# Top-16 searches over 112 rank pairs instead of 256, and searches that read and write in place

## The chip, the cores and the metric

The kernel runs on one core of a Trainium2 chip. The metric is the time of one execution on the device, in microseconds (us). A core has TensorE (matrix products, into PSUM), VectorE (elementwise work, reductions, searches), ScalarE (activation functions, copies), GpSimd (here only the issue of indirect DMAs, the gathers) and SyncE (here only the issue of plain DMAs). All queues share 16 DMA engines.

## The reference

Two layers over 512 tokens of width 1024, all in float32. Layer 0 mixes tokens by a short gated convolution, layer 1 by forgetting attention against a K/V stream made once after layer 0. What matters here is the channel mixer of both layers, PEER: each token has 8 heads; a head scores its query against two sets of 128 sub-keys, keeps the 16 best of each, forms the 16 x 16 sums of the two, and keeps the 16 best sums. Each names one of 16384 experts.

```python
q = (ht @ w_q).reshape(t, PEER_HEADS, 2, PEER_HALF)
sub_scores = jnp.einsum('thpd,hpkd->thpk', q, sub_keys).astype(jnp.float32)
s_top, i_top = lax.top_k(sub_scores, PEER_TOPK)
cand_s = (s_top[:, :, 0, :, None] + s_top[:, :, 1, None, :]).reshape(t, PEER_HEADS, PEER_TOPK * PEER_TOPK)
cand_i = (i_top[:, :, 0, :, None] * PEER_N_KEYS + i_top[:, :, 1, None, :]).reshape(...)
best_s, best_pos = lax.top_k(cand_s, PEER_TOPK)
expert_idx = jnp.take_along_axis(cand_i, best_pos, axis=-1)
gates = jax.nn.softmax(best_s, axis=-1)
# per token: act = gelu(u[expert] . x); out = sum of gate * act * v[expert]
```

Both inputs of the sums are sorted from best to worst. A pair of ranks (a, b), counted from 0, can be among the 16 best sums only if (a+1)(b+1) is at most 16.

## The kernel before

The 512 tokens are four tiles of 128, one token per partition. In each layer tiles 0 and 1 are *gathered*: for each of the 128 (head, rank) slots of a token GpSimd fetches a row of u, then later a row of v, by an indirect DMA of 128 rows of 4 KB (`gather`, L1653 to L1659) into a ring of 8 buffers; VectorE forms the dot product (`dot`, L1369 to L1375) or adds the weighted row (`add`, L1377 to L1385). A tile has 256 such *takes*, 128 dots and then 128 adds, so a layer has 512. Tiles 2 and 3 are *dense*: all 16384 experts are computed on TensorE, from chunks of u and v (1 MB each) that SyncE streams through three buffers (`dense_acts` L669, `dense_sums` L681), and are weighted by gate matrices that are zero outside the chosen experts.

Routing is on VectorE. A tile has 16 lists of 128 scores (8 heads, two sides). `route_lists` (L1252) copies g lists into a staging buffer, lets `top16` (L1346) find the 16 best and their places, and copies both to where heads read them. `route_heads` (L1264) forms 16 x 16 sums per head, finds the 16 best with `top16`, splits each place into its two ranks by a shift (L1279) and a mask (L1280), and looks up the two key numbers by comparing ranks with 0..15 (L1284), multiplying with the numbers (L1289) and adding up (L1292). `top16` is two rounds of MAX8 (the 8 largest) and FIND_INDEX8 (their places), with a MATCH_REPLACE8 between the rounds that overwrites the first 8 by a very low value. Every step waits for the one before by a semaphore (`me.sync`).

Tile 0 is routed alone (`route`, L1327) in two loop turns with g = 4, beside TensorE's `project_rest` (L505); `add_rest` (L1231), the norm and `rest_scores` (L549) follow. Tiles 1 to 3 are routed with g = 2, in 12 *pieces* a tile: 8 of lists and 4 of heads. The order on VectorE is written out in `experts` (L1476): 18 takes; pieces of tiles 2 and 3 in turn, one take behind each; in layer 0 the 12 pieces of tile 1 with two takes ahead of each; takes up to number 192 (layer 0) or 128 (layer 1); then `window_gates` (L1441), in which VectorE, ScalarE and TensorE build the gate matrices in 32 units with one take each; then the other takes with a `weigh_chunk` (L1453) every 7 or 8 of them, and in layer 1 the pieces of tile 1, one behind every third take.

ScalarE evacuates the dense activations with a gelu (L902). Between them it computes the gelu of tile 0's dots (L948), which waits for dot 128: in layer 0 ahead of chunk 12 of 32, in layer 1 after all 32. TensorE may be 4 chunks ahead of ScalarE. Ahead of the dense stage layer 0 streams 32 chunks of adaLN weights (`ada_second`, L737) through two buffers.

## Time and profile before

| | us |
|---|---|
| median of 3 runs | 3546.79 (3542.47 to 3558.0) |
| the profiled execution | 3547.67 |
| its span | 3545.9 |
| granted TensorE clock, mean | 0.914 |
| TensorE busy (matmul) | 2965.4, 84% |
| VectorE busy | 2192.2, 62% |
| GpSimd busy | 1258.4, 35% |
| ScalarE busy | 563.0, 16% |
| moved by DMA | 991 MB, 280 GB/s over the span |

No engine is busy throughout. The chain that ended last is 48% TensorE, 22% DMA and 15% VectorE, so the stages have to be read one by one. All times below are us from the start of the span; tiles are named by the program's buffers (big, rows, hs, psum).

### The profile page before, as it was taken

Reading aid. Unit: us, or ns where it says so; the run is one execution under the profiler, and the core shown is the slowest. Engines: PE = TensorE matmul, PEld = TensorE weight load, DVE = VectorE, ACT = ScalarE, POOL = GpSimd, SP = SyncE. Lnnn points to the kernel's source line nnn. Section 1 sums busy time; section 2 is a strip of 40 time slices with the busy share of each in tenths; the row PEclk is TensorE's granted clock in tenths of the full one; section 3 lists DMA queues with packets and bytes.
Section 4 is the critical chain, followed back from the end, with each engine's and each line's share of the span. In section 5 each row is a group of like instructions: output and inputs, shape, how many; then the busy total and the mean of one; then the engine's idle time right before and its main releaser. Section 6 shows DMA issues by size and latency. Waiting matters only on the chain.

```text
span 3545.9 us, 33253 instructions
## 1 busy us (share of the span) xinstructions
PE 2965.4 (84%) x11580; PEld 2004.3 (57%) x11580; DVE 2192.2 (62%) x4190; ACT 563.0 (16%) x1340; POOL 1258.4 (35%) x1028
## 2 busy tenths in 40 slices
PE   8898884688769798899979988899956999788994
PEld 6447651477654465565446557668845456455641
DVE  0214889967897465565231223889689966765667
ACT  0101110101490000000022332111039100000000
POOL 0000311366535465444000000311663436654564
PEclk9999995698889899999999988999978999889997
DMA  8224668899859999999622114556985989999997
GB/s 323 71 80 159 240 223 303 304 405 399 323 190 373 363 411 363 364 388 389 237 90 81 36 36 143 219 204 208 413 335 186 336 295 410 402 406 383 378 409 302
DMA packets 260812, 991.36 MB, mean 280 GB/s; under 512 B 24628, under 2 KB 57652, under 8 KB 227124
## 3 DMA queue, kind: packets, MB, share of 16 engines
q0 software_dynamic: 147456, 536.94, 39.9%
q1 hardware_dynamic: 109856, 438.33, 32.8%
q10 hardware_dynamic: 3352, 14.18, 1.0%
q8 instruction: 85, 1.39, 0.2%
q14 instruction: 63, 0.52, 0.0%
HBM read 970.32 MB, written 19.04 MB: 279 GB/s over the span
## 4 chain that ended last, share of the span: by engine, by line
PE 48%; DMA 22%; DVE 15%; ACT 7%; issue 4%; POOL 3%; SPq 1%; DVEq 0%; ACTq 0%; POOLq 0%
PE psum L689 17%; PE psum L677 10%; DMA big<-in_v,idx 7%; PE psum L525 5%; DMA big<-in_u,idx 5%; PE psum L491 5%; DMA wring<-in_d 4%; POOL big L1658 3%; ACT rows L927 3%; PE psum L599 2%; DMA rows<-in_d 2%; DVE big L1374 2%; PE psum L716 2%; PE psum L572 2%; ACT rows L930 1%
## 5 line engine op out<-in xcount | busy, mean ns | idle before, releaser
L1658 POOL DMA_INDIRECT big<-in_u,idx x512 | 627.3, 1225 | 1632.0 <-DVE idx L1295 870.7
L1658 POOL DMA_INDIRECT big<-in_v,idx x512 | 630.9, 1232 | 622.0 <-DVE hs L1384 512.8
L1384 DVE SCALAR_TENSOR_TENSOR hs<-big,dots,hs 128x1024 f32<-128x1024 f32 x512 | 646.2, 1285 | 180.4 <-DMA big<-in_v,idx 179.5
L1374 DVE CUSTOM_DVE_ANT_0 big<-big,hs 128x1024 f32<-128x1024 f32 x512 | 615.8, 1225 | 186.8 <-DMA big<-in_u,idx 180.0
L677 PE MATMUL psum<-hT,wring 128*128 128x256 f32 x2720 | 611.8, 385 | 103.6 <-DMA wring<-in_d 73.2
L677 PEld LDWEIGHTS psum<-hT,wring 128*128 128x128 f32 x2720 | 525.9, 194 | 198.4 <-issue 95.7
L689 PE MATMUL psum<-wring,big 128*128 128x512 f32 x1376 | 603.7, 594 | 22.3 <-DMA wring<-in_v 20.7
L689 PEld LDWEIGHTS psum<-wring,big 128*128 128x128 f32 x1376 | 261.9, 191 | 335.0 <-issue 308.6
L677 PE MATMUL psum<-hT,rows 128*128 128x256 f32 x1376 | 314.2, 388 | 39.2 <-DMA rows<-in_d 39.2
L902 ACT ACTIVATE big<-psum 128x512 f32<-128x512 f32 x128 | 76.1, 597 | 1523.6 <-PE psum L677 1523.6
L677 PEld LDWEIGHTS psum<-hT,rows 128*128 128x128 f32 x1376 | 268.0, 195 | 88.4 <-issue 51.2
L689 PE MATMUL psum<-rows,big 128*128 128x512 f32 x672 | 295.4, 592 | 2.1 <-DVE big L1439 1.5
L716 PE MATMUL psum<-rows 128*128 128x128 f32 x1024 | 168.4, 332 | 140.6 <-ACT rows L930 128.8
L525 PE MATMUL psum<-hT,wring 128*128 128x128 f32 (+1 forms) x1024 | 236.1, 386 | 10.8 <-DMA wring<-in_wstream 7.9
L716 PEld LDWEIGHTS psum<-rows 128*128 128x128 f32 x1024 | 155.3, 239 | 153.8 <-DVE big L1439 101.7
L689 PEld LDWEIGHTS psum<-rows,big 128*128 128x128 f32 x672 | 127.5, 190 | 153.8 <-issue 151.1
L525 PEld LDWEIGHTS psum<-hT,wring 128*128 128x128 f32 x1024 | 158.1, 196 | 73.9 <-DMA wring<-in_wstream 9.0
L1461 DVE TENSOR_TENSOR big<-big 128x512 f32<-128x512 f32 x64 | 44.0, 688 | 205.3 <-ACT big L902 193.2
L491 PE MATMUL psum<-hT,wring 128*128 128x512 f32 x384 | 165.1, 592 | 0.7 <-ACT hT L823 0.7
L927 ACT ACTIVATE rows<-kc,hT 128x128 f32<-128x128 f32 x512 | 155.8, 389 | 0.0
L1571 DVE TENSOR_TENSOR psum<-psum,kc 128x128 f32<-128x128 f32 x64 | 17.5, 297 | 205.1 <-PE psum L614 205.1
L745 PE MATMUL psum<-wring,rows 128*32 128x256 f32 x512 | 60.8, 623 | 83.0 <-DMA wring<-in_wstream 83.0
(181 smaller groups left out, 2461.4 us busy)
## 6 DMA issues: line engine op xcount, KB each, us to landing
wring<-in_wstream SPq DMA_DIRECT2D x116, 1024.0 KB, 5.0
wring<-in_v SPq DMA_DIRECT2D x86, 1024.0 KB, 9.3
wring<-in_d SPq DMA_DIRECT2D x85, 1024.0 KB, 8.0
rows<-in_d SPq DMA_DIRECT2D x43, 1024.0 KB, 8.1
rows<-in_v SPq DMA_DIRECT2D x42, 1024.0 KB, 9.3
spread<-wring SPq DMA_DIRECT2D x32, 512.0 KB, 4.5
big<-spread SPq DMA_DIRECT2D x16, 1024.0 KB, 22.0
big<-in_wfirst SPq DMA_DIRECT2D x8, 1024.0 KB, 22.4
```

The lines of the kernel that those rows point to most:

```text
L491: mm = pe.matmul(ps[2 * third + jj], wring[:, n % 2, k, jj * P:(jj + 1) * P], hT[:, k, :], start=(k == 0), stop=(k == KB - 1))
L525: mm = pe.matmul(ps[c % 2][:, 0:n], wring[:, c // 2, k, c % 2 * P:(c % 2 + 1) * P], hT[:, k, rest * P:rest * P + n], start=(k == 0), stop= ...
L572: mm = pe.matmul(ps[4 * (1 - n % 2) + t][:, 0:CW], hT[:, k, t * P:(t + 1) * P], wring[:, n % 2, k, :], start=(k == 0), stop=(k == KB - 1))
L599: mm = pe.matmul(ps[0], wring[:, s, k, q * P:(q + 1) * P], (hT, hqT)[q][:, k, :], start=(k == 0), stop=(k == KB - 1))
L677: mm = pe.matmul(ps[a % 4][:, b * DT:(b + 1) * DT], d_u[p % DSLOTS][:, k, b * P:(b + 1) * P], hT[:, k, GATHERED * P:S], start=(k == 0), st ...
L689: mm = pe.matmul(ps[4 + 2 * d + half], act_s[:, act_slot(n) + b, d * P:(d + 1) * P], d_v[p % DSLOTS][:, b, half * 512:(half + 1) * 512], s ...
L716: mm = pe.matmul(ps[2 * (u % 2) + j // 4][:, j % 4 * NK:(j % 4 + 1) * NK], oh2[L][u % 2][:, j, :], ohg[u % 2][:, j, :], start=True, stop=True)
L902: act.activation(act_s[:, act_slot(n):act_slot(n) + 2, :], ps[(PAIRS * L + n) % 4].rearrange("p (b t) -> p b t", b=2), ACT.Gelu_apprx_tanh ...
L927: me(act.activation(hot[:, j, :], iota_keys, ACT.Abs, scale=-1.0, bias=sel_T[:, 1, u * U_TOK + j:u * U_TOK + j + 1]))
L1374: dve.tensor_tensor_reduce(buf, buf, hs[:, t, :], 1.0, 0.0, ALU.mult, ALU.add, dots[:, t, s:s + 1]).then_inc(g_used, 1)
L1384: dve.scalar_tensor_tensor(total, ring[:, q % RING, :], dots[:, t, s:s + 1], total, ALU.mult, ALU.add).then_inc(g_used, 1)
L1658: pool.indirect_dma_start(ring[:, q % RING, :], None, table, bass.IndirectOffsetOnAxis(ap=idx[:, t, s:s + 1], axis=0)).then_inc(g_got[q % ...
```

## The change

1. Only 112 of the 256 pairs of ranks are summed and searched: all 16 columns for the first 4 ranks of side one (64 pairs), and the first 4 columns for the other 12 ranks (48 pairs). Every pair that can be among the 16 best is in these. The sums are two additions into one row of 112.
2. The place found no longer splits by a shift and a mask alone. Places below 64 are 16 a + b, the others are 64 + 4 (a - 4) + b. Six small integer steps take the place of two: the rank of side one is found as the larger of (p >> 4) + 12 and p >> 2 and compared with 12..27 instead of 0..15, that of side two by a mask of 15 or 3.
3. Lists of tiles 1 to 3: the staging copy is gone. The first round of `top16` reads the scores themselves, MATCH_REPLACE8 writes its result into the staging buffer, and the second round reads that. Best values go straight to where heads read them, places into one buffer a tile, cast once after the last piece.
4. Heads of tiles 1 to 3: best sums go straight into bs, without a copy. Tile 0 keeps its copies.

```diff
@@ -34,6 +34,9 @@
 CW = 256
 EPS = 1e-6
 LOWEST = -3.0e38
+FULL_A, FEW_B = 4, 4
+CANDS = FULL_A * TOPK + (TOPK - FULL_A) * FEW_B
+SHIFTED = FULL_A * TOPK // FEW_B - FULL_A
 FR = 112
 
 
@@ -188,6 +191,7 @@
         ident = kc[:, K_ID:K_ID + P]
         mask = kc[:, K_MASK:K_MASK + P]
         iota = kc[:, K_IOTA:K_IOTA + TOPK]
+        iota_shifted = kc[:, K_IOTA + SHIFTED:K_IOTA + SHIFTED + TOPK]
         iota_keys = kc[:, K_IOTA:K_IOTA + NK]
         one = kc[:, K_ONE:K_ONE + 1]
 
@@ -261,8 +265,10 @@
                 n, at = g * 256, 2 * g * 256
                 def cut(a, b, **dims):
                     return mem[:, a:b].rearrange("p (l k) -> p l k", **dims) if dims else mem[:, a:b]
-                self.cand = mem[:, 0:n].rearrange("p (h a b) -> p h a b", h=g, a=TOPK)
-                self.candf = cut(0, n, l=g)
+                best = cut(0, n, l=g)
+                self.candf = best[:, :, 0:CANDS]
+                self.cand_few = best[:, :, 0:FULL_A * TOPK].rearrange("p h (a b) -> p h a b", a=FULL_A)
+                self.cand_more = best[:, :, FULL_A * TOPK:CANDS].rearrange("p h (a b) -> p h a b", b=FEW_B)
                 self.pick1, self.pick2 = cut(n, 2 * n, k=TOPK), cut(0, n, k=TOPK)
                 self.stage = cut(n, n + g * NK, l=g)
                 self.tv, self.tif = cut(at, at + 256, l=LISTS), cut(at + 256, at + 512, l=LISTS)
@@ -270,6 +276,7 @@
                 self.tv4, self.ti4 = cut(at, at + k, l=g), cut(at + k, at + 2 * k, l=g).bitcast(U32)
                 self.bv4, self.bp4 = cut(at + 2 * k, at + 3 * k, l=g), cut(at + 3 * k, at + 4 * k).bitcast(U32)
                 self.ra4, self.rb4 = cut(at + 4 * k, at + 5 * k).bitcast(U32), cut(at + 5 * k, at + 6 * k).bitcast(U32)
+                self.places = cut(2 * n + 768, 2 * n + 1024, l=LISTS).bitcast(U32) if g == 2 else None
                 self.e1, self.e2 = cut(at + 6 * k, at + 7 * k), cut(at + 7 * k, at + 8 * k)
 
         in_hs = Scratch(hs[:, 1:NT, :].rearrange("p a b -> p (a b)"), 4)
@@ -1247,7 +1254,7 @@
                 return 5 * g + 3
 
             def head_steps(g):
-                return 5 * g + 11
+                return 5 * g + 16
 
             def route_lists(L, t, i, g):
 
@@ -1255,8 +1262,18 @@
                 stage, tv, tif, tv4, ti4 = r.stage, r.tv, r.tif, r.tv4, r.ti4
                 if t != 1:
                     dve.wait_ge(s_out[L], g * i + (g + (LISTS if t else 0)))
-                me(dve.tensor_copy(stage, sc1[:, g * i:g * i + g, :] if t == 1 else sc[:, t, bass.ds(g * i, g), :]))
-                top16([stage[:, l, :] for l in range(g)], tv4, ti4)
+                if t:
+                    lists = slice(g * i, g * i + g)
+                    from_scores = sc1[:, lists, :] if t == 1 else sc[:, t, lists, :]
+                    top16([from_scores[:, l, :] for l in range(g)], [stage[:, l, :] for l in range(g)],
+                          tv[:, lists, :], r.places[:, lists, :])
+                    if lists.stop == LISTS:
+                        me(dve.tensor_copy(tif, r.places))
+                    me.sync()
+                    return
+                me(dve.tensor_copy(stage, sc[:, t, bass.ds(g * i, g), :]))
+                stages = [stage[:, l, :] for l in range(g)]
+                top16(stages, stages, tv4, ti4)
                 me(dve.tensor_copy(tv[:, bass.ds(g * i, g), :], tv4))
                 me(dve.tensor_copy(tif[:, bass.ds(g * i, g), :], ti4))
                 me.sync()
@@ -1265,23 +1282,37 @@
 
                 r, n = in_rest[t] if t else in_hs, g * TOPK
                 full = [P, g, TOPK, TOPK]
-                cand, pick1, pick2, bv4 = r.cand, r.pick1, r.pick2, r.bv4
+                pick1, pick2, bv4 = r.pick1, r.pick2, r.bv4
+                more_a, more_b = r.e1.bitcast(U32), r.e2.bitcast(U32)
                 bp4, ra4, rb4 = r.bp4, r.ra4, r.rb4
                 dense = t >= GATHERED
                 e1, e2 = ((dsel[:, t - GATHERED, c, bass.ds(n * i, n)] if dense else (r.e1, r.e2)[c]) for c in range(2))
                 by_head = r.tv.rearrange("p (h c) k -> p h c k", c=2)
                 idx_by_head = r.tif.rearrange("p (h c) k -> p h c k", c=2)
                 hh = bass.ds(g * i, g)
-                me(dve.tensor_tensor(cand, by_head[:, hh, 0, :].unsqueeze(3).to_broadcast(full),
-                                     by_head[:, hh, 1, :].unsqueeze(2).to_broadcast(full), ALU.add))
-                top16([r.candf[:, l, :] for l in range(g)], bv4, bp4.rearrange("p (l k) -> p l k", l=g))
-                me(dve.tensor_copy(bs[:, PLACE[t], hh, :], bv4))
+                for cand, rows_a, cols_b in ((r.cand_few, slice(0, FULL_A), slice(0, TOPK)),
+                                             (r.cand_more, slice(FULL_A, TOPK), slice(0, FEW_B))):
+                    part = [P, g, rows_a.stop - rows_a.start, cols_b.stop]
+                    me(dve.tensor_tensor(cand, by_head[:, hh, 0, rows_a].unsqueeze(3).to_broadcast(part),
+                                         by_head[:, hh, 1, cols_b].unsqueeze(2).to_broadcast(part), ALU.add))
+                sums = [r.candf[:, l, :] for l in range(g)]
+                top16(sums, sums, bs[:, PLACE[t], g * i:g * i + g, :] if t else bv4,
+                      bp4.rearrange("p (l k) -> p l k", l=g))
+                if t == 0:
+                    me(dve.tensor_copy(bs[:, PLACE[t], hh, :], bv4))
+                me(dve.tensor_scalar(more_a, bp4, 2, None, ALU.logical_shift_right))
                 me(dve.tensor_scalar(ra4, bp4, 4, None, ALU.logical_shift_right))
-                me(dve.tensor_scalar(rb4, bp4, TOPK - 1, None, ALU.bitwise_and))
-
-                for pick, rank in ((pick1, ra4), (pick2, rb4)):
-                    me.sync(0 if pick is pick1 else 1)
-                    me(dve.tensor_tensor(pick, iota.unsqueeze(1).to_broadcast([P, n, TOPK]),
+                me(dve.tensor_scalar(more_b, bp4, float(FULL_A * TOPK), float(TOPK - FEW_B), ALU.is_lt, ALU.mult))
+                me.sync(1)
+                me(dve.scalar_tensor_tensor(ra4, ra4, float(SHIFTED), more_a, ALU.add, ALU.max))
+                me.sync(1)
+                me(dve.tensor_scalar(more_b, more_b, float(FEW_B - 1), None, ALU.add))
+                me.sync()
+                me(dve.tensor_tensor(rb4, bp4, more_b, ALU.bitwise_and))
+
+                for pick, rank, steps in ((pick1, ra4, iota_shifted), (pick2, rb4, iota)):
+                    me.sync(1)
+                    me(dve.tensor_tensor(pick, steps.unsqueeze(1).to_broadcast([P, n, TOPK]),
                                          rank.unsqueeze(2).to_broadcast([P, n, TOPK]), ALU.is_equal))
                 for c, pick in enumerate((pick1, pick2)):
                     me.sync(1)
@@ -1343,7 +1374,7 @@
                 else:
                     route_heads(L, t, i - LISTS // 2, 2)
 
-            def top16(lists, best, where):
+            def top16(lists, rests, best, where):
 
                 def settle():
                     me.sync()
@@ -1351,15 +1382,15 @@
                 for r in range(2):
                     w = slice(8 * r, 8 * r + 8)
                     settle()
-                    for l, values in enumerate(lists):
+                    for l, values in enumerate((lists, rests)[r]):
                         me(dve.max(best[:, l, w], values))
                     settle()
-                    for l, values in enumerate(lists):
+                    for l, values in enumerate((lists, rests)[r]):
                         me(dve.max_index(where[:, l, w], best[:, l, w], values))
                     if r == 0:
                         settle()
                         for l, values in enumerate(lists):
-                            me(dve.match_replace(values, best[:, l, w], values, LOWEST))
+                            me(dve.match_replace(rests[l], best[:, l, w], values, LOWEST))
                 me.sync()
 
             def landed(q):
```

## Rows read from the trace of the kernel before

**Rows 1.** The page: busy time by engine; DMA share in 40 slices.
```profile
PE 2965.4 (84%) x11580; PEld 2004.3 (57%) x11580; DVE 2192.2 (62%) x4190; ACT 563.0 (16%) x1340; POOL 1258.4 (35%) x1028
...
DMA  8224668899859999999622114556985989999997
```

**Rows 2.** Chain that ended last, near its end: start, duration, what.
```profile
3511.64 7.74 DMA big<-in_v,idx
```

**Rows 3.** Groups by form, VectorE: shapes xcount | busy us, mean ns | idle before.
```profile
L1358 DVE FIND_INDEX8 rows<-rows 128x8 uint32<-128x128 f32 x128 | 35.0, 285 | 0.4 <-issue 0.3
L1355 DVE MAX8 rows<-rows 128x8 f32<-128x128 f32 x128 | 31.2, 285 | 7.3 <-DVE rows L1258 0.9
L1358 DVE FIND_INDEX8 rows<-rows 128x8 uint32<-128x256 f32 x64 | 26.0, 419 | 0.6 <-issue 0.6
L1355 DVE MAX8 rows<-rows 128x8 f32<-128x256 f32 x64 | 24.1, 418 | 3.3
...
L1362 DVE MATCH_REPLACE8 rows<-rows 128x256 f32<-128x256 f32 x32 | 12.8, 409 | 0.0
```

**Rows 4.** Timeline, VectorE, one head piece: start, duration, line, operation, shapes.
```profile
519.88 0.69 DVE L1275 TENSOR_TENSOR rows<-rows 128x512 f32<-128x512 f32 x1
520.67 0.75 DVE L1355 MAX8 rows<-rows 128x8 f32<-128x256 f32 x2
...
525.29 0.18 DVE L1278 COPY rows<-rows 128x32 f32<-128x32 f32 x1
525.38 0.17 DVE L1279 TENSOR_SCALAR rows<-rows 128x32 uint32<-128x32 uint32 x1
...
525.67 1.29 DVE L1284 TENSOR_TENSOR rows<-kc,rows 128x512 f32<-128x512 f32 x2
```

**Rows 5.** Timeline, VectorE, one list piece and the dot behind it.
```profile
480.79 0.29 DVE L1258 COPY hs<-big 128x256 f32<-128x256 f32 x1
481.18 0.49 DVE L1355 MAX8 hs<-hs 128x8 f32<-128x128 f32 x2
...
484.62 0.18 DVE L1260 COPY hs<-hs 128x32 f32<-128x32 f32 x1
...
484.92 1.22 DVE L1374 CUSTOM_DVE_ANT_0 big<-big,hs 128x1024 f32<-128x1024 f32 x1
```

**Rows 6.** Timelines of TensorE and VectorE: project_rest, and the first step of add_rest.
```profile
342.49 41.71 PE L512 MATMUL psum<-wring,big 128*128 128x256 f32 x192 [0.37 <-ACT big L864]
...
384.41 1.89 DVE L1239 TENSOR_TENSOR big<-psum,rows 128x512 f32<-128x512 f32 x3
```

**Rows 7.** Timeline, VectorE: the last wait for scores; idle time before in brackets.
```profile
499.04 0.29 DVE L1258 COPY rows<-big 128x256 f32<-128x256 f32 x1 [1.37 <-ACT big L861]
```

**Rows 8.** Windows: length, busy (instructions) of five engines, PEclk, DMA share, GB/s.
```profile
520.00:605.00 85.00, 36.78 (x308) 11.49 (x312) 79.75 (x223) 7.28 (x19) 9.16 (x8) 0.52 0.81 294
606.00:660.00 54.00, 20.95 (x180) 6.45 (x176) 48.66 (x192) 4.21 (x11) 21.62 (x18) 0.50 0.97 374
682.00:706.00 24.00, 24.00 (x113) 21.13 (x112) 22.76 (x64) 1.79 (x3) 5.23 (x4) 1.00 0.72 247
706.00:783.00 77.00, 77.00 (x358) 67.58 (x356) 51.90 (x87) 4.78 (x8) 51.11 (x41) 1.00 0.98 390
2472.00:2597.00 125.00, 125.00 (x580) 109.69 (x578) 80.84 (x134) 13.84 (x21) 81.44 (x65) 1.00 1.00 402
2862.00:2902.00 40.00, 38.67 (x132) 25.05 (x133) 37.83 (x92) 1.19 (x2) 9.79 (x8) 1.00 0.74 272
```

**Rows 9.** Timelines of ScalarE, TensorE and VectorE: four long waits, in brackets.
```profile
812.71 0.31 ACT L948 ACTIVATE dots<-dots 128x128 f32<-128x128 f32 x1 [56.55 <-DVE dots L1374]
...
813.56 9.18 PE L677 MATMUL psum<-hT,wring 128*128 128x256 f32 x32 [30.41 <-ACT big L902]
...
2625.41 0.31 ACT L948 ACTIVATE dots<-dots 128x128 f32<-128x128 f32 x1 [26.27 <-DVE dots L1374]
...
2861.96 0.69 DVE L1461 TENSOR_TENSOR big<-big 128x512 f32<-128x512 f32 x1 [21.58 <-ACT big L902]
```

## The prediction, made before the changed kernel ran

> **What bounds the kernel now.** The page comes first: TensorE is busy 84% of the span, VectorE 62%, and the row of DMA slices reads 8 or 9 in most of the slices in which experts run (counted from 0: 6 to 10, 12 to 18, 28, 29 and 31 to 38) [rows 1]. So this is a kernel in which three things take turns. VectorE's searches, which the change touches, are a small part of it, and what they are worth has to be read stage by stage. I read, in this order: the chain that ended last, merged by time, for who leads in each stage; the timelines of VectorE, TensorE and ScalarE at each handover; the windows, for how full the DMA engines are there.
>
> The chain gives these stages. (a) Tile 0 is routed alone on VectorE while TensorE does project_rest. (b) rest_scores on TensorE; VectorE does list pieces of tiles 2 and 3 as scores come. (c) A stretch led by VectorE: head pieces of tiles 2 and 3 and, in layer 0, the twelve pieces of tile 1, with dots in between. (d) Pure dots and adds, led by the gathers. (e) window_gates, a fixed rhythm of some 140 us. (f) The dense products, led by TensorE and DMA. The last thing to land in the kernel is a gather of layer 1 [rows 2].
>
> **The price of one instruction.** MAX8 takes 285 ns over 128 columns and 418 over 256; FIND_INDEX8 285 and 419; MATCH_REPLACE8, over 256, 409 [rows 3]. So each has a fixed part and 1.04 ns a column. 144 columns fewer (256 to 112) save 0.150 us on each, and they run back to back, so the busy time saved is path time of the engine. A head has 5 passes (MAX8 twice, FIND_INDEX8 twice, MATCH_REPLACE8 once): 0.75 us a head.
>
> **A head piece of two heads (tiles 1 to 3).** Searches: 2 x 0.75 = 1.50 us saved. The sums: one addition of 512 columns costs 0.79 us from its start to the first MAX8 [rows 4]; two of 128 and 96 columns, by the same 1.04 ns a column, last about 0.29 and 0.26 us; back to back and with the same 0.1 us ahead of MAX8 that is 0.56, so 0.23 saved. The small steps: the copy into bs and the two bit operations take 0.38 us up to the first comparison (525.29 to 525.67), with starts 0.09 us apart where nothing is waited for and each 0.17 to 0.18 long [rows 4]. The new ones are six: three back to back (0, 0.09, 0.18), then two that wait for an earlier one (0.30, 0.39), then one that waits for the last (0.59), and the comparison at 0.68: 0.30 to 0.31 us more, the copy already left out. Net 1.50 + 0.23 - 0.31 = **1.42 us** a head piece. Bounds: with each of the six waiting for the one before, at 0.2 us a step, the small part is 1.2 us and the piece saves 0.9; with none waiting it saves 1.6. I take 1.42, by the spacing in the rows.
>
> A rule of the Trainium skill speaks against this part: "VectorE: DVE Perf Modes", section "The DRAIN you can't avoid", says that the next operation starts only when the pipe has emptied, and advises fewer operations. The rows above show starts 0.09 us apart for operations that last 0.17, so here small operations do overlap. By that rule the six would cost about 1.05 us and a head piece would save near 1.05 instead of 1.42.
>
> **A list piece (two lists, tiles 1 to 3).** The staging copy costs 0.39 us (480.79 to 481.18), and the two closing copies 0.30 us (484.62 to 484.92) [rows 5]. Both go; the searches keep their width of 128. The last piece of a tile adds one cast of 256 columns with its wait, about 0.33 us (estimate: a copy of that width is 0.29 in the same rows). **0.69 us** a piece, 0.36 for a tile's last. Nothing is added to another queue, and no wait on another engine is new.
>
> **Tile 0 (four lists or four heads a call).** Lists are unchanged. A head call saves 20 x 0.150 = 3.0 on the searches, about 0.54 on the sums, and pays about 0.45 for the small steps (its copy stays): 3.1 us, two calls a layer, 6.2 us a layer.
>
> **Where it is on the path, stage by stage.**
>
> (a) Routing ends and the first addition of add_rest starts at 384.41. But TensorE's project_rest ends at 342.49 + 41.71 = 384.20 [rows 6]: the two are level. With routing 6.2 us shorter the first half of add_rest (3.6 us, banks already done) moves ahead of 384.20, and the second half then waits for TensorE. Only 3.7 of the 6.2 us are gained. Layer 1 shows the same pattern at the same distances. **3.7 us, twice.** What is late next is project_rest.
>
> (b) VectorE waits for scores at nearly every even piece, the last time at 499.04 by 1.37 us [rows 7]. So the savings of the first six pairs become longer waits and are worth nothing. Four list pieces stand behind the last wait, two of them the last of their tile: 2 x 0.69 + 2 x 0.36 = 2.1 us, in each layer.
>
> (c) From there VectorE leads. Layer 0: 2.1 + 8 head pieces x 1.42 (11.4) + tile 1's 8 list pieces (5.5 - 0.3 = 5.2) + its 4 head pieces (5.7) = 24.4 us by 706. Layer 1: 2.1 + 11.4 = 13.5 us by 2472; tile 1 comes later there.
>
> (d) This time doesn't all reach the end, because the gathers then fill the DMA engines: share 0.98 at 390 GB/s from 706 to 783 and 1.00 at 402 from 2472 to 2597, against 0.72 at 247 just ahead of 706 [rows 8]. What ends (d) is that all bytes due by then have moved: the gathers up to take 192 (layer 0) or 128 (layer 1) and TensorE's stream of d chunks. If VectorE is x earlier, the gathers are x further on, but the chunks, 1.05 MB in 6.9 us = 152 GB/s (580 matmuls in the 125 us from 2472 [rows 8], 32 of them a chunk [rows 9]), are not: they still have to be moved. The gain is x (1 - 152/405) = 0.62 x. Layer 0: 24.4 x 0.62 = 15.2; the stream of adaLN chunks ahead of it (606 to 660 at a share of 0.97 [rows 8]) slips a little as gathers crowd it, for which I take off 1: **14 us**. Does anything else hold the stage? ScalarE does its gelu of tile 0 at chunk 12, and waits 56.6 us for dot 128; TensorE stands 30.4 us behind that. In layer 1 ScalarE waits 26.3 us for dot 128 after the 32 chunks are done [rows 9]. Both waits are longer than the gain, so they shrink and don't end it. Layer 1: 13.5 x 0.62 = **8.4 us**.
>
> (e) and layer 0's (f) start at fixed takes, in the same state as before, and shift as a whole: no further gain.
>
> (f) in layer 1 holds tile 1's pieces, one after every third add. Eight list pieces and the first head piece save 5.2 + 1.4 = 6.6 us, and then VectorE waits 21.6 us at 2861.96 for ScalarE's gelu of chunk 32, that is for TensorE's pace [rows 9]: those 6.6 us only lengthen the wait. Three head pieces stand behind it, 4.3 us in a stretch with DMA at 0.74 [rows 8]; by the same 0.62 that is **2.7 us**.
>
> Sum: 3.7 + 14 + 3.7 + 8.4 + 2.7 = 32.5 us. The profiled execution took 3547.67 (span 3545.9 and 1.8 around it); 3547.67 - 32.5 = 3515.2. The median, 3546.79, is 0.9 less. Forecast **3515 us**.
>
> **Rivals.**
> 1. *Time on VectorE turns into time at the end one for one.* DMA's priority among queues might let gathers take their part while chunks give way unharmed (TensorE has 30 us of slack in layer 0). Then 3.7 + 24.4 + 3.7 + 13.5 + 4.3 = 49.6 us: 3498. Against it: a share of 1.00 is bytes, and the bytes don't change. 0.10.
> 2. *The DMA engines take nearly all.* If the gathers brought forward push the stream ahead of them back by as many bytes (606 to 660 is already at 0.97), (c) gives back 0.15 x or so instead of 0.62: 7.4 + 3.7 + 2.0 = 13 us, 3534, no change by the bound below. Against it: 520 to 605 has room, at 0.81, and so has the stretch just ahead of 706, at 0.72 [rows 8]. 0.13.
> 3. *Slower: the crowded stream.* In layer 0 the adaLN stream has only two buffers, and TensorE waits for each chunk; a chunk of 16 matmuls comes every 4.4 us from 520 to 605 (308 in 85 us) and every 4.8 from 606 to 660 (180 in 54) [rows 8], 32 in all. If the denser gathers stretch each by over 1 us, the d stream starts over 31 us late, the slack of 30.4 us [rows 9] is gone, and every further us is late for the window. At 1.8 us more a chunk the start is 58 us late, 27 beyond the slack, against 15 us gained elsewhere: about 3560. "DMA: Bandwidth & Descriptors", section on arbitration, in the Trainium skill has each DMA engine serve its queues in turn, packet by packet, which is how a gather could hold up a chunk. It decides only from 1 us more a chunk, and the gathers brought forward by 682 are some 2 MB, 5 us of all DMA engines over the whole stream. 0.03.
> 4. *The change doesn't do what it says*: searches of 112 columns cost as those of 256 (no gain in heads). Then only copies go: (2.1 + 5.2 + 2.1) x 0.62 = 6 us, less the small steps, 3542. The two widths in rows 3 speak against it. 0.02.
>
> The forecast has the remaining 0.72.
>
> **How the numbers follow.** About 0.5%, 17.7 us, is what a measurement of this kernel can tell from no change, so "faster" ends at 3529. The forecast's own spread: head piece 0.9 to 1.6 instead of 1.42 moves the sum by -11 to +4; the factor 0.45 to 0.8 instead of 0.62 by -7 to +8: about 3503 to 3530. With part of rival 2 the range is 3502 to 3534, which leaves out the one-for-one case, most of 3 and 4, and the edge of 2. Faster: 0.72 x 0.96 + 0.10 + a little of 2 = 0.81; slower 0.03; no change 0.16.
>
> **What would show it.** Right: MAX8 of 112 columns near 268 ns; head pieces with a dot 9.2 instead of 10.7 us apart; ScalarE's gelu of dot 128 near 794 in layer 0 (812.7 before), with TensorE's stall behind it near 15 us instead of 30; the window's first product near 921 instead of 939; VectorE's wait for chunk 32 in layer 1 near 28 us instead of 21.6; add_rest's second half waiting for TensorE. Wrong: the gelu of dot 128 moved by 28 (rival 1) or by 5 (rival 2); adaLN chunks over 5 us apart (rival 3). Then the factor of (d), not the price of the instructions, would be the step that failed; a small part above 0.9 us ahead of the first comparison would fail the other one.

## The result, and the profile after

The changed kernel takes 3521.34 us (median of 8 runs, 3509.95 to 3532.39) against 3549.61 for the kernel before in the same session (8 runs, 3542.44 to 3559.68): ratio 0.9918, 95% interval 0.9897 to 0.9940, or 28.3 us less. The forecast was 32.5 us less. The profiled execution took 3523.99 (span 3522.2).

The page of the kernel after, busy time of VectorE and the slices of DMA; to be read beside [rows 1] (here and below, `...` marks lines left out):

```profile
PE 2973.1 (84%) x11580; PEld 2011.7 (57%) x11580; DVE 2121.2 (60%) x4168; ACT 563.3 (16%) x1340; POOL 1248.9 (35%) x1028
...
DMA  8224668899769999899622114657986989999997
```

VectorE is busy 71.0 us less, the kernel is 28 us shorter. The rest has to be found in stages.

The searches, groups by form (line, operation, forms, count; busy us, mean ns; idle before), which answer to [rows 3]:

```profile
L1389 DVE FIND_INDEX8 rows<-rows 128x8 uint32<-128x128 f32 x96 | 26.2, 285 | 0.1
L1386 DVE MAX8 rows<-rows 128x8 f32<-128x128 f32 x96 | 23.3, 284 | 3.3
L1389 DVE FIND_INDEX8 rows<-rows 128x8 uint32<-128x112 f32 x64 | 16.4, 269 | 0.3 <-issue 0.3
L1386 DVE MAX8 rows<-rows 128x8 f32<-128x112 f32 x64 | 14.5, 268 | 3.3
L1393 DVE MATCH_REPLACE8 rows<-rows 128x112 f32<-128x112 f32 x32 | 8.0, 259 | 0.0
```

One head piece on VectorE's timeline (start, us, line and operation), to be read beside [rows 4]:

```profile
513.81 0.45 DVE L1296 TENSOR_TENSOR rows<-rows 128x128 f32<-128x128 f32 x2
514.37 0.45 DVE L1386 MAX8 rows<-rows 128x8 f32<-128x112 f32 x2
...
517.49 0.18 DVE L1303 TENSOR_SCALAR rows<-rows 128x32 uint32<-128x32 uint32 x1
517.58 0.17 DVE L1304 TENSOR_SCALAR rows<-rows 128x32 uint32<-128x32 uint32 x1
517.67 0.17 DVE L1305 TENSOR_SCALAR rows<-rows 128x32 uint32<-128x32 uint32 x1
517.79 0.19 DVE L1307 SCALAR_TENSOR_TENSOR rows<-rows 128x32 uint32<-128x32 uint32 x1
517.90 0.17 DVE L1309 TENSOR_SCALAR rows<-rows 128x32 uint32<-128x32 uint32 x1
518.11 0.19 DVE L1311 TENSOR_TENSOR rows<-rows 128x32 uint32<-128x32 uint32 x1
518.21 1.28 DVE L1315 TENSOR_TENSOR rows<-kc,rows 128x512 f32<-128x512 f32 x2
...
521.93 1.22 DVE L1405 CUSTOM_DVE_ANT_0 big<-big,hs 128x1024 f32<-128x1024 f32 x1
```

The piece lasts 521.93 - 513.81 = 8.12 us against 9.51 before: 1.39 saved, where 1.42 was forecast. The sums take 0.56 to the first MAX8, as forecast; the six small steps take 0.72 (forecast 0.68).

The handovers on the timelines: add_rest on VectorE (layer 0), the gelu of dot 128 on ScalarE in each layer, the stall of TensorE behind it, VectorE's wait for chunk 32 in layer 1. They answer to [rows 6, 9]:

```profile
384.11 1.89 DVE L1246 TENSOR_TENSOR big<-psum,rows 128x512 f32<-128x512 f32 x3 [2.20 <-PE psum L519]
...
793.02 0.31 ACT L955 ACTIVATE dots<-dots 128x128 f32<-128x128 f32 x1 [45.05 <-DVE dots L1405]
...
2599.86 0.31 ACT L955 ACTIVATE dots<-dots 128x128 f32<-128x128 f32 x1 [19.46 <-DVE dots L1405]
...
2835.71 0.69 DVE L1492 TENSOR_TENSOR big<-big 128x512 f32<-128x512 f32 x1 [27.78 <-ACT big L909]
```

Add_rest now waits 2.20 us for project_rest, and 2.14 in layer 1. TensorE's stall at 793.87 is 18.90 us (30.41 before), the window's first product comes at 918.02 (938.90 before, forecast near 921).

**By stage.** Both kernels were profiled a second time (spans 3548.0 and 3511.8). Means of two profiles each, taken as the distance between two marks; the gains add up to 29.9 of the 30.0 us between the means of the spans (3546.95 and 3517.0).

| stage, from mark to mark | before | after | gained | forecast |
|---|---|---|---|---|
| layer 0: start to the last additions of add_rest | 388.8 | 384.9 | 3.9 | 3.7 |
| to gelu of dot 128 | 422.5 | 406.4 | 16.1 | 14 |
| to the window's first product | 126.5 | 124.8 | 1.7 | 0 |
| to the first dense sum (window) | 134.6 | 134.3 | 0.2 | 0 |
| to the end of the dense stage | 733.2 | 738.4 | -5.3 | 0 |
| to TensorE's turn (transpose) of the attention's result, layer 1 | 331.6 | 331.2 | 0.5 | 0 |
| layer 1: to the last additions of add_rest | 119.0 | 114.8 | 4.2 | 3.7 |
| to the window's first product | 373.4 | 363.8 | 9.5 | 8.4 |
| to the first dense sum | 135.4 | 135.1 | 0.3 | 0 |
| to the end of the last adds | 756.9 | 758.1 | -1.2 | 2.7 |

So routing and what follows it gave what was forecast; the two dense stages didn't. In layer 1 the 2.7 us didn't come. In layer 0 the dense stage looks 5.3 us longer.

### The profile page after: what moved, and what is told of

Read it like the earlier page. It is cut to its first block and busy times, and to the rows that moved or that the text cites. A ratio compares the mean times of both kernels' runs of the same rounds, so it can differ in the third digit from the quotient of the medians.

```text
span 3522.2 us, 33254 instructions
## 1 busy us (share of the span) xinstructions
PE 2973.1 (84%) x11580; PEld 2011.7 (57%) x11580; DVE 2121.2 (60%) x4168; ACT 563.3 (16%) x1340; POOL 1248.9 (35%) x1028
## 3 DMA queue, kind: packets, MB, share of 16 engines
q8 instruction: 85, 1.39, 0.2%
## 5 line engine op out<-in xcount | busy, mean ns | idle before, releaser
L1689 POOL DMA_INDIRECT big<-in_v,idx x512 | 621.9, 1215 | 636.6 <-DVE hs L1415 526.2
L696 PE MATMUL psum<-wring,big 128*128 128x512 f32 x1376 | 603.7, 594 | 21.7 <-DMA wring<-in_v 20.1
```

Source lines behind the costliest of these rows:

```text
L696: mm = pe.matmul(ps[4 + 2 * d + half], act_s[:, act_slot(n) + b, d * P:(d + 1) * P], d_v[p % DSLOTS][:, b, half * 512:(half + 1) * 512], s ...
L1689: pool.indirect_dma_start(ring[:, q % RING, :], None, table, bass.IndirectOffsetOnAxis(ap=idx[:, t, s:s + 1], axis=0)).then_inc(g_got[q % ...
```

## Experiments

Ratios are to the kernel before, in the same session. They compare with 0.9918 above and with 0.9907 of the next run.

**after_again**: the kernel after, unchanged.

> The changed kernel once more, as the yardstick of this call and for a second profile. My theory of the stages: VectorE's head pieces 8.1 us from dot to dot, the gelu of tile 0's dot 128 in layer 0 near 793 and in layer 1 near 2600. Open is whether the 6.7 us that the profile loses between layer 0's first dense product (21.4 us early) and its end (14.6 us early), and the 2.6 us lost in layer 1's dense stage, belong to the change. If they do, this profile has the same lengths, 740 us from the first product to the end of layer 0's dense stage; if the length is scatter between executions, it comes out anywhere between 730 and 742. Ratio 0.992.

3522.18 us, ratio 0.9907, interval 0.9889 to 0.9925. The result holds.

**before_again**: the kernel before, unchanged, run once.

> The kernel before, for a second profile of it: how much the length of a stage varies between two executions. If the 6.7 us lost in layer 0's dense stage are scatter, this profile's length from the first product to the end of that stage differs from 733.4 us by several us.

3549.82 us, span 3548.0; it gave the second profile of the table.

**pairs_only**: heads as after, lists as before.

```diff
-                if t:
+                if False:
                     lists = slice(g * i, g * i + g)
...
-                top16(sums, sums, bs[:, PLACE[t], g * i:g * i + g, :] if t else bv4,
+                top16(sums, sums, bv4,
```

> The 112 pairs alone: lists of all tiles with their staging copy and closing copies, best sums copied into bs, as before. My theory: head pieces save 1.33 us each (the copy of 0.09 stays), 12 behind the last wait for scores in layer 0, 8 in layer 1, 3 behind the wait for chunk 32. At 0.62: 9.9 + 6.6 + 2.5, and 3.7 twice for tile 0: 26 us by the prediction's sum, 3523; by the sum less what the dense stages lost in the first profile, 17 us, 3532. Rival, that most of the gain is in the lists: under 12 us.

3527.7 us, ratio 0.9926 (0.9908 to 0.9944): 26 us of 3557.5 (20 to 33). That is what the prediction's sum gives for this part, and the 17 us of the other reckoning lie outside.

**in_place_only**: lists as after, heads over 256 pairs as before.

```diff
-                for cand, rows_a, cols_b in ((r.cand_few, slice(0, FULL_A), slice(0, TOPK)),
-                                             (r.cand_more, slice(FULL_A, TOPK), slice(0, FEW_B))):
...
+                me(dve.tensor_tensor(cand, by_head[:, hh, 0, :].unsqueeze(3).to_broadcast(full),
+                                     by_head[:, hh, 1, :].unsqueeze(2).to_broadcast(full), ALU.add))
```

> The other half of the change alone: lists of tiles 1 to 3 searched in the scores, best values written where they are wanted, heads with 256 sums as before. My theory: 0.69 us a list piece, of which only the four behind the last wait for scores and, in layer 0, tile 1's eight count (7.3 us and 2.1 us), and 0.09 us a head piece: 8.4 and 2.8 us, at 0.62 together 7 us: 3542, ratio 0.998. Nothing in tile 0. Rival: one for one, with all list pieces counting, 24 x 0.69 + 16 x 0.69 = 28 us.

3550.42 us, ratio 0.9980 (0.9964 to 0.9997): 7 us (1 to 13), as expected, and not the rival's 28. The two parts alone give 0.0074 and 0.0020, together 0.0094 or 33 us of 3555; both at once gave 0.0082 and 0.0093. They add up within the intervals, and about four fifths of the gain are the pairs.

**tile0_only**: 112 pairs for tile 0 alone, the rest as before.

```diff
                 if t == 0:
...
+                    for cand, rows_a, cols_b in ((r.cand_few, slice(0, FULL_A), slice(0, TOPK)),
...
+                else:
+                    cand = r.cand
```

> The 112 pairs for tile 0 alone; tiles 1 to 3 search 256 sums and copy as before. My theory: routing ends 6.2 us earlier in each layer but add_rest's second half waits for project_rest, so 3.7 us are gained twice: 7.4 us, ratio 0.998. Rival: all 6.2 us arrive, 12.4 us, ratio 0.9965. In the profile a wait of 2.2 us of VectorE for TensorE between the halves of add_rest.

3545.8 us, ratio 0.9975 (0.9961 to 0.9989): 8.9 us (4 to 14). That interval holds the forecast's 2 x 3.7 = 7.4, and the rival's 12.4 as well, so the time alone doesn't decide. The profile does: VectorE waits 2.28 us for project_rest in layer 0 and 2.13 in layer 1, where it didn't wait before, so not all of the 12.4 us taken off VectorE are passed on.

**pad_c**: the kernel after with idle additions (maximum of a row with itself) on VectorE at the end of stage (c): 20 of them in layer 0, 12 in layer 1.

```diff
                 gate_weights(L, 0)
+                if L == 1:
+                    pad(12)
...
                     gate_weights(L, 1)
+                    pad(20)
```

> The changed kernel with idle work put on VectorE at the end of stage (c): 20 additions-like operations of 1024 columns behind tile 1's routing in layer 0 (about 25 us) and 12 behind the head pieces in layer 1 (about 15 us), on a scratch row that nothing reads. It measures the factor of stage (d) by itself. My theory, 0.62: the gelu of dot 128 comes 15.5 us later in layer 0 and 9.3 us later in layer 1 than in the changed kernel, TensorE's stall in layer 0 grows from 18.9 to about 34 us, and the kernel is about 25 us slower than the changed one. Rival 1 (one for one): 25 and 15 us, 40 us in all. Rival 2 (the DMA engines take nearly all): 5 and 3 us, 8 in all.

3549.92 us, ratio 0.9985 (0.9974 to 0.9997). VectorE's timeline in each layer, and the gelus of dot 128 behind:

```profile
675.83 25.16 DVE L1564 TENSOR_TENSOR rows<-rows 128x1024 f32<-128x1024 f32 x20
...
808.54 0.31 ACT L955 ACTIVATE dots<-dots 128x128 f32<-128x128 f32 x1 [56.25 <-DVE dots L1405]
...
2456.83 15.07 DVE L1564 TENSOR_TENSOR rows<-rows 128x1024 f32<-128x1024 f32 x12
```

40.2 us of VectorE's time cost 0.0078 of the kernel against after_again (0.9907) and 0.0067 against the result (0.9918), or 27.7 and 23.8 us: 0.69 and 0.59, between 0.5 and 0.9 by the intervals of the first pair. From add_rest to the gelu, layer 0 is 424.5 - 406.4 = 18.1 us longer, 0.72 of the pad; layer 1 368.8 - 359.9 = 8.9, 0.59. So the factor of stage (d) is about 0.6 to 0.7, not 1 and not 0.15.

**late_weigh**: the first chunk of layer 1 is weighed at add 36, not 28, to take the 27.8 us wait away.

```diff
-WEIGH_AT = ((48, 7), (28, 8))
+WEIGH_AT = ((48, 7), (36, 8))
```

> The changed kernel with one number changed: in layer 1 the first dense chunk is weighed behind take 36 of the dense stage instead of 28, and so are all others 8 takes later. My theory: the 27.8 us wait of VectorE for ScalarE's gelu of chunk 32 swallows all that tile 1's first nine pieces save, and the gathers stand still in it; with the wait gone VectorE is up to 27.8 us further on, and at 0.62 that is 17 us at the end: near 3504 us, ratio near 0.987. Rival: the dense stage moves the same bytes in any case and the DMA engines have no room, so nothing is gained: 3521, ratio 0.992. Second rival: weighing later makes TensorE wait for its weighed chunks, and it is slower than the changed kernel.

3533.66 us, ratio 0.9939 (0.9921 to 0.9956): slower than the kernel after in the same session (0.9907) by 0.0032, 11 us; the intervals just touch. The theory (3504 us) falls. The time is the second rival's, but not its reason: TensorE's wait for a weighed chunk in that stage is 1.5 us, and the wait that grew, from 1.9 to 9.73 us, is for a chunk of v that DMA brings. TensorE's and VectorE's timelines show that stall and where the time won by VectorE went:

```profile
2847.03 3.78 PE L696 MATMUL psum<-wring,big 128*128 128x512 f32 x4 [9.73 <-DMA wring<-in_v]
...
3278.24 0.29 DVE L1422 TENSOR_TENSOR dots<-dots,gates 128x128 f32<-128x128 f32 x1 [52.19 <-ACT dots L955]
```

VectorE still waits for a gelu, now tile 1's at the end of its dots, 52.19 us. That pointed to this gelu as what swallows VectorE's savings. The kernels before and after have the same wait, and a wait for a chunk ahead of it (before, then after):

```profile
3259.72 0.69 DVE L1461 TENSOR_TENSOR big<-big 128x512 f32<-128x512 f32 x1 [3.15 <-ACT big L902]
3287.39 0.29 DVE L1391 TENSOR_TENSOR dots<-dots,gates 128x128 f32<-128x128 f32 x1 [23.55 <-ACT dots L948]
```

```profile
3235.73 0.69 DVE L1492 TENSOR_TENSOR big<-big 128x512 f32<-128x512 f32 x1 [15.07 <-ACT big L909]
...
3263.40 0.29 DVE L1422 TENSOR_TENSOR dots<-dots,gates 128x128 f32<-128x128 f32 x1 [23.55 <-ACT dots L955]
```

Behind the gelu the last adds take 233.7 to 234.5 us in both kernels.

**gelu_m24, gelu_m25**: the gelu of tile 1 in layer 1 two chunks earlier, and one chunk (25).

```diff
-GELU1_AT = (17, 26)
+GELU1_AT = (17, 24)
```

> The kernel after, but ScalarE does tile 1's gelu in layer 1 two chunks earlier (behind its chunk 56 instead of 58). Theory (the end hangs on that gelu, which VectorE awaits for 23.55 us in every run so far, with 234 us of adds behind it): the gelu comes some 23.6 us earlier, against 3263.1 in the kernel after, the wait of 23.55 falls to near nothing, the adds behind it start that much earlier and the end moves by 0.62 x 23.6 = 14.6 us, because the chunks of d still to come have to be moved as well: about 3507 us, ratio to the kernel before near 0.987. Rival A (one for one, the adds alone set the end): 23.6 us, ratio 0.984. Rival B (DMA has no room in this stretch, the wait only turns into waits for gathers): as the kernel after, 0.991.

> The same with the gelu one chunk earlier (behind chunk 57). Theory: gelu some 13.8 us earlier, VectorE's wait for it 9.8 instead of 23.55 us, end 0.62 x 13.8 = 8.6 us earlier than the kernel after: ratio near 0.989. Rival A: 0.987. Rival B: 0.991.

3521.63 us, ratio 0.9909 (0.9894 to 0.9925), and 3519.2 us, 0.9911 (0.9890 to 0.9932): as the kernel after. The wait went as expected, 23.55 to 0.4 us, and 9.8. Its place was taken, as VectorE's waits over layer 1's dense stage show (in all, times, longest), in gelu_m24 and then in the kernel after:

```profile
DVE hs L1415 <- DMA big<-in_v,idx: 87.3, 97, 2.2
DVE big L1405 <- DMA big<-in_u,idx: 71.9, 82, 2.5
DVE big L1492 <- ACT big L909: 68.9, 9, 27.8
```

```profile
DVE hs L1415 <- DMA big<-in_v,idx: 97.9, 95, 2.5
DVE big L1405 <- DMA big<-in_u,idx: 69.7, 78, 2.6
DVE big L1492 <- ACT big L909: 42.9, 2, 27.8
```

My theory that the end hangs on this gelu, with 0.62 of the time, falls: its 0.987 lies outside gelu_m24's interval (gelu_m25's 0.989 doesn't, so that run alone wouldn't tell). The time is rival B's, but again not its reason. The 23.2 us didn't turn into waits for gathers, which got 8.4 us less; 26.0 us more went into waits for TensorE's chunks. TensorE in turn stalls five times for a chunk of d from DMA, 71.2 us in all, where it does so four times, 57.6 us, in the kernel after.

**late_gelu_m23**: both, the first chunk weighed at add 36 and the gelu behind chunk 55.

```diff
-WEIGH_AT = ((48, 7), (28, 8))
+WEIGH_AT = ((48, 7), (36, 8))
...
-GELU1_AT = (17, 26)
+GELU1_AT = (17, 23)
```

> The kernel after, with the first chunk of layer 1 weighed at add 36 instead of 28 (as in late_weigh) and the gelu of tile 1 behind chunk 55 instead of 58. late_weigh showed that without the early leash VectorE reaches tile 1's last dot 52 us ahead of the gelu. Theory: with both undone at once the wait for the gelu is under 20 us and the lead is kept, so the end is 0 to 8 us earlier than in the kernel with the gelu two chunks earlier: ratio 0.985 to 0.987. Rival (the gathers that run ahead crowd TensorE's stream, as the extra stall of 9.7 us in late_weigh hinted): no better than the gelu moved alone, 0.987 to 0.990.

3520.78 us, ratio 0.9910 (0.9894 to 0.9927), the rival's case. It takes back what late_weigh lost and no more; VectorE then waits 123.5 us for chunks in that stage. No version was found that beats the kernel after.

**pad_f**: 16 idle additions (20.1 us) in layer 1's dense stage ahead of the first chunk weighed.

```diff
+                        if L == 1 and i in (4, 10):
+                            pad(8)
                         if i == GATES1_END:
```

> The kernel after with 16 idle additions of 1024 columns (maximum of a row with itself, 1.26 us each, 20.1 us in all) on VectorE in layer 1's dense stage, at adds 4 and 10 of it, ahead of the first chunk weighed. Theory (VectorE's pace there is swallowed by its wait of 27.8 us for chunk 32 of TensorE): the wait falls to about 7.7 us and the end doesn't move, ratio as the kernel after, 0.991 to 0.992. Rival (time on VectorE is passed on there as in the stretches that it leads, by 0.6 to 0.75): 12 to 15 us slower than the kernel after, ratio near 0.995.

3531.85 us, ratio 0.9938 (0.9924 to 0.9952). The wait for chunk 32 fell exactly by the pad, and yet the kernel is 0.0020 (against 0.9918) to 0.0031 (against 0.9907) slower: 7 to 11 us, 0.35 to 0.55 of the pad. That is outside the theory's 0.992 and nearer the rival's 0.995, but the interval overlaps those of the kernel after (0.9889 to 0.9925 and 0.9897 to 0.9940), so the size is rough. VectorE's and TensorE's timelines:

```profile
2844.19 0.69 DVE L1492 TENSOR_TENSOR big<-big 128x512 f32<-128x512 f32 x1 [7.60 <-ACT big L909]
...
2850.56 2.08 PE L696 MATMUL psum<-wring,big 128*128 128x512 f32 x2 [7.10 <-DMA wring<-in_v]
```

TensorE's stall for a chunk of v is 7.10 us here and 1.9 in the kernel after. So a part of the cost may come through TensorE, whose chunk meets the gathers that the pad moved there; the run doesn't separate that from the rest.

**pad_behind**: 12 idle additions (15.1 us) at adds 30 and 33, among tile 1's last head pieces.

```diff
+                        if L == 1 and i in (30, 33):
+                            pad(6)
```

> The kernel after with 12 idle additions of 1024 columns (1.26 us each, 15.1 us in all) on VectorE in layer 1's dense stage, at adds 30 and 33 of it: behind the first chunk weighed, among tile 1's three last head pieces, which the prediction took to be passed on to the end by 0.62. Theory A (as predicted: VectorE's time behind the wait for chunk 32 reaches the end by 0.62): tile 1's gelu comes later than 524.5 us behind the stage's first sum, the end 9.3 us later, ratio near 0.994. Theory B (VectorE runs ahead of TensorE's chunks there, as its later wait of 15.07 us for a chunk and the one of 23.55 us for the gelu say): the gelu stays at 524 to 525 us behind the first sum, VectorE's last wait for a chunk ahead of it falls from 15.07 to between 0 and 9 us, the end is within 3 us of the kernel after, ratio 0.991 to 0.992.

3526.41 us, ratio 0.9909 (0.9894 to 0.9924), which speaks for theory B. Its profile, the longest of its five runs (3529.52), speaks for A: the gelu 530.6 us behind the first sum, the stage 764.5 us instead of 758. VectorE's wait ahead of the gelu fell from 15.07 to 1.06. The time rules out A's 0.994, the profile shows 6.5 us more in the stage, so this doesn't settle the size of the term.

## Where layer 1's dense stage spends its time

The windows of the stage, cut at the same distances from its first sum: 50 us, to the first chunk weighed (97), to 150, to 450, to 525 (the gelu), to the last add. Columns: window, its length, busy time of PE, PEld, DVE, ACT, POOL, then PEclk, DMA share, GB/s. Before:

```profile
2765.00:2815.00 50.00, 50.00 (x117) 22.11 (x117) 46.09 (x144) 0.00 (x0) 25.39 (x21) 1.00 0.98 369
2815.00:2862.00 47.00, 46.22 (x124) 23.18 (x122) 23.94 (x66) 0.60 (x1) 11.09 (x9) 1.00 0.92 317
2862.00:2915.00 53.00, 51.67 (x176) 33.50 (x177) 50.83 (x104) 1.79 (x3) 19.69 (x17) 1.00 0.78 284
2915.00:3215.00 300.00, 260.19 (x888) 172.12 (x887) 203.66 (x280) 14.22 (x22) 186.58 (x153) 0.94 1.03 407
3215.00:3290.00 75.00, 59.33 (x196) 39.00 (x195) 34.74 (x59) 2.58 (x5) 30.25 (x26) 0.89 0.90 346
3290.00:3521.00 231.00, 202.73 (x552) 104.50 (x550) 167.20 (x136) 2.98 (x5) 142.79 (x120) 0.95 1.01 401
```

After:

```profile
2739.00:2789.00 50.00, 50.00 (x118) 22.19 (x117) 46.34 (x135) 0.00 (x0) 26.29 (x22) 1.00 1.01 397
2789.00:2836.00 47.00, 45.97 (x124) 23.03 (x122) 18.11 (x55) 0.60 (x1) 9.20 (x8) 1.00 0.86 293
2836.00:2889.00 53.00, 52.18 (x179) 33.93 (x180) 49.98 (x118) 1.79 (x3) 22.70 (x20) 1.00 0.84 305
2889.00:3189.00 300.00, 258.34 (x878) 171.25 (x877) 203.30 (x284) 13.62 (x21) 185.29 (x153) 0.93 1.03 407
3189.00:3264.00 75.00, 59.08 (x199) 38.73 (x198) 29.02 (x49) 3.18 (x6) 28.34 (x23) 0.89 0.85 319
3264.00:3497.00 233.00, 204.74 (x557) 105.45 (x555) 168.48 (x137) 2.98 (x5) 141.01 (x120) 0.95 1.01 401
```

Length times rate adds up to 289 MB in both, and in every variant (288.8 to 289.4): the stage moves a fixed number of bytes. I take 407 GB/s, which it holds over 300 us in both kernels, as its full rate. So 289 MB need 710 us, and each window loses its length times (1 - rate/407). This is bookkeeping: the losses add up to the stage's length less 710 us whatever caused them. What they show is where. In us:

| window | before | after | gelu_m24 | pad_f | pad_behind |
|---|---|---|---|---|---|
| 0 to 50 | 4.7 | 1.2 | 1.6 | 13.8 | 3.7 |
| to 97 (wait for chunk 32) | 10.4 | 13.2 | 13.0 | 5.9 | 13.5 |
| to 150 (last head pieces) | 16.0 | 13.3 | 13.4 | 12.2 | 21.0 |
| to 450 | 0 | 0 | 0 | 5.9 | 2.2 |
| to 525 (wait for the gelu) | 11.2 | 16.2 | 4.2 | 11.2 | 6.1 |
| to the end | 3.4 | 3.4 | 9.5 | 11.4 | 8.3 |
| lost in all | 45.7 | 47.3 | 41.7 | 60.4 | 54.8 |

The rows of the three variants aren't shown. The table has one profile of each, with lengths of 756, 758, 752, 770 and 765 us. The second profile of the kernel before gives 4.8, 10.3, 16.3, 0, 12.5 and 3.4, in all 47.3; that of the kernel after 1.8, 13.0, 13.5, 0, 14.9 and 4.0, in all 47.2. So the pattern repeats in each kernel, and the totals of before and after don't differ. Of the variants some is scatter between runs: gelu_m24's profile is the shortest of its runs, those of pad_f (3544.18, median 3531.85) and pad_behind are the longest of theirs. In the means of two profiles the change moved bytes ahead in the first window (3.2 us) and among the last head pieces (2.7 us, just the forecast term). Both came back as lost rate: 2.8 where VectorE waits for chunk 32, 3.7 where it waits at the end of tile 1's dots (5.0 in the profile of the table). VectorE standing still isn't free there: no buffer comes free, and GpSimd issues no gather for as long, as its timeline in the kernel after shows at the end of each wait (idle time in brackets):

```profile
2837.86 0.94 POOL L1689 DMA_INDIRECT big<-in_v,idx  x1 [27.89 <-DVE hs L1415]
...
3267.43 1.74 POOL L1689 DMA_INDIRECT big<-in_v,idx  x1 [25.44 <-DVE hs L1415]
```

That is how I read the windows; pad_f's timed 7 to 11 us support it, and no run separates it from TensorE's stalls. The DMA share falls less than the rate (0.86 in the second window after, against 1.03 at 407 GB/s); by the share the losses are 34.3 and 36.2 us instead of 45.7 and 47.3, so about a quarter of them is slower moving and not idle engines. Taking the gelu's wait away in gelu_m24 won 12.0 us of rate in that window, and 6.1 were lost again behind it.

## Why the prediction was right, and where it wasn't

The total (32.5 forecast, 28.3 measured, 30.0 between the profiles) comes from steps that mostly held, and partly from errors that cancel: by the table of stages (a) and (d) gave 33.7 us where 29.8 were forecast, stages without a term 2.7, and the two dense stages took 6.5 where 2.7 were to be gained. That the total is off by only 4 us is in that part luck.

- **Prices.** Right: 268 ns for MAX8 over 112 columns, forecast 268; a head piece 1.39 us cheaper (1.42). The six small steps took 0.72 us (forecast 0.68), with starts 0.09 us apart where nothing is waited for. Rival 4 is out. The prediction read "VectorE: DVE Perf Modes" in the Trainium skill, section "The DRAIN you can't avoid", as saying that every next operation waits for an empty pipe, which would put the six steps at about 1.05 us. The same paragraph adds that a next operation that isn't held starts earlier, and the starts 0.09 us apart agree with that half of it.
- **(a) Tile 0's route: 3.7 us twice.** Right: 3.9 and 4.2, with VectorE now waiting 2.20 us for project_rest, and the same wait in tile0_only.
- **(b) Savings ahead of the last score are worth nothing.** Right as far as read: that wait grew from 1.37 us at 499.04 to 2.23 at 494.92.
- **(c) VectorE's share: 24.4 and 13.5 us.** From add_rest to the gate weights layer 0 takes 292.4 instead of 315.8 us, 23.4 less, and layer 1 13.7 less (means of two profiles).
- **(d) The factor 0.62.** Of the right size: 16.1 / 23.4 = 0.69 in layer 0, 9.5 / 13.7 = 0.70 in layer 1; pad_c, which asks the same in reverse, 0.72 and 0.59. One for one (rival 1) would have been 24.4, nearly nothing (rival 2) 4. The gelu of dot 128 was forecast at 794 and came at 793.02; TensorE's stall was forecast near 15 and is 18.9. The runs show the factor's size; that it comes from the bytes of TensorE's chunks, as the prediction argues, none of them tests by itself. The 1 us off for a crowded adaLN stream (and rival 3) did not show: the d stream behind it began 275 us after add_rest, 279 before.
- **(e) The windows.** Fixed, as forecast, to 0.3 us; between the gelu and the window layer 0 gained a further 1.7 us that no term had.
- **(f) in layer 1: the step that failed.** The term was 2.7 us: three head pieces behind the wait for chunk 32, passed on by 0.62. The stage came out 1.2 us longer instead, which is no change: the two profiles of the kernel before differ by 1.9 in it. The forecast took that wait for the last one; VectorE has two more, 3.15 us for a chunk and 23.55 us for tile 1's gelu. The first grew to 15.07, and the windows show 3.7 us of rate lost there (mean of two profiles). The other half of the step, that the 6.6 us ahead "only lengthen the wait", held by the wait itself (21.58 to 27.78), but not in what it is worth: in pad_f VectorE's time there cost the end 0.35 to 0.55 of it. The 6.6 us saved there still gained nothing by the end of the stage. The cause is read from the windows and waits and not shown by a run of its own: pad_behind, which asks for this term, has a time that speaks against the 0.62 and a profile that speaks for about 0.4.
- **(f) in layer 0, "shift as a whole".** Two profiles of after are 5.3 us longer here than two of before. The stage has no routing in layer 0, so it runs the same instructions in every kernel; the changed kernel and its variants (12 profiles) scatter from 732.9 to 740.4 us in it, and the two of before are at the low end (733.4, 732.9). tile0_only and pad_c, which keep little of the gain ahead of that stage, have 737.2 and 737.6, so the length doesn't follow what is saved. Whether the change costs anything there stays open.

## What to carry to other kernels

Where gathers into a few buffers share the DMA engines with a weight stream, count bytes per stage before pricing an engine's time: here layer 1's dense stage moved 289 MB in every kernel, at 407 GB/s where it ran full, and its length went with the stretches in which the rate was lower. A microsecond saved on VectorE was worth 0.6 to 0.7 where it brought bytes forward ahead of a full stretch, and nothing measurable where it ended in a wait that stopped the gathers too. Look for the last wait of a stage, not for the first long one, and don't expect that taking it away pays by its length: taking a wait of 23.55 us away gave nothing that five runs could tell.

## What was not expected of the hardware

In layer 1's dense stage TensorE stalls four times for a chunk, by 9.5 to 15.9 us in the kernel before and 10.7 to 15.9 in the kernel after. TensorE's timeline in the kernel after, and SyncE's queue ahead of one stall (start, us, line, transfer):

```profile
3006.11 9.64 PE L684 MATMUL psum<-hT,rows 128*128 128x256 f32 x32 [10.65 <-DMA rows<-in_d]
3079.68 8.71 PE L684 MATMUL psum<-hT,wring 128*128 128x256 f32 x32 [15.74 <-DMA wring<-in_d]
3151.85 10.16 PE L684 MATMUL psum<-hT,wring 128*128 128x256 f32 x32 [15.27 <-DMA wring<-in_d]
3226.11 8.88 PE L684 MATMUL psum<-hT,rows 128*128 128x256 f32 x32 [15.92 <-DMA rows<-in_d]
```

```profile
3043.34 0.37 SPq L385 DMA_DIRECT2D wring<-in_v  x1
3043.75 0.47 SPq L404 DMA_DIRECT2D big<-spread  x1
3050.20 10.94 SPq L381 DMA_DIRECT2D wring<-in_d  x1
3061.19 1.30 SPq L385 DMA_DIRECT2D rows<-in_v  x1
```

Behind the fetch of `big<-spread` (1 MB) the issue of the next chunk occupies SyncE's queue for 10.94 us, where the others shown take 0.4 to 1.3, and TensorE stalls next. The order is the same at all four stalls of both kernels, with issues of 9.5 to 11.3 us. That the fetch is the cause was not tried. ScalarE's chunk, and VectorE's behind it, can't come before TensorE's, so these four are the next place to look in this stage. In gelu_m24 a fifth came with the gelu's wait gone.
